# Copying the attention's output bank out first, moving two products between engines in a recurrent block, and making the second layer's memory fold beside attention

**Profile.** How to read it: one execution, slowest core, us unless ns; L and a number is a source line. 1 busy time by engine, 2 the same in 40 slices (tenths; PEclk the granted TensorE clock), 3 DMA queues, 4 the chain that set the end, 5 groups by cost and what they waited for, 6 DMA issues and landing times.

```text
span 2490.3 us, 33827 instructions; the slowest of 8 cores (2482.2 to 2490.3 us)
## 1 busy us (share of the span) xinstructions
PE 2113.8 (85%) x11708; PEld 1070.0 (43%) x11904; DVE 1214.4 (49%) x1667; ACT 1064.1 (43%) x2141; POOL 418.1 (17%) x383
## 2 busy tenths in 40 slices
PE   0789656776788879989999999887689989999998
PEld 0334345553444335544444444443235544444443
DVE  2357657764355438941132114697669832132212
ACT  2524456663344447741132125565657631232111
POOL 3052286730000000000000000256510000000000
PEclk9899867668999989999999999998899999999999
DMA  9300132300413030036612323444530135512421
GB/s 188 100 1 1 27 125 86 97 24 26 93 35 70 33 118 1 3 75 110 119 60 68 68 51 92 104 77 91 104 119 1 35 68 111 110 52 62 75 43 60
DMA packets 39951, 173.10 MB, mean 70 GB/s; under 512 B 6300, under 2 KB 7388, under 8 KB 29416
## 3 DMA queue, kind: packets, MB, share of 16 engines
q0 software_dynamic: 18784, 95.97, 21.3%
q1 hardware_dynamic: 21000, 74.95, 8.9%
HBM read 247.30 MB, written 17.47 MB: 106 GB/s over the span
## 4 chain that ended last, share of the span: by engine, by line
PE 70%; DVE 12%; ACT 7%; issue 6%; DMA 2%; POOL 2%; DVEq 0%; SPq 0%; ACTq 0%; POOLq 0%
PE ps L95 68%; PE ps L99 3%; DVE xc L135 3%; DVE xcf L135 1%; DVE xc L152 1%; ACT junkb L113 1%; DMA posi<-positions 1%; DVE tmp L135 1%; DVE mxa L146 1%; DVE oa L135 1%; DMA xb<-x 1%; DVE nY L126 0%; ACT L113 0%; DMA fst<-wkv_r 0%; POOL qaug L157 0%
## 5 line engine op out<-in xcount | busy, mean ns | idle before, releaser
L95 PE MATMUL ps<-hT,w 128*128 128x512 bf16 x2758 | 612.6, 382 | 19.0 <-DVE actT L126 10.7
L95 PEld LDWEIGHTS ps<-hT,w 128*128 128x128 bf16 x2816 | 276.8, 98 | 352.9 <-issue 26.1
L126 DVE TENSOR_TENSOR actT<-sg,ps 128x512 bf16<-128x512 f32 x176 | 120.9, 688 | 482.1 <-PE ps L95 474.4
L113 ACT ACTIVATE sg<-ps 128x512 f32<-128x512 f32 x176 | 104.9, 597 | 487.6 <-PE ps L95 487.6
L95 PE MATMUL ps<-w,actT 128*128 128x512 bf16 x1376 | 304.3, 379 | 1.8 <-issue 0.2
L135 DVE SCALAR_TENSOR_TENSOR tmp<-ps,rs,gx 128x1024 f32<-128x1024 f32 x96 | 123.1, 1283 | 268.1 <-ACT rs L113 266.2
L169 POOL DMA_DIRECT2D w<-w_r x66 | 35.0, 532 | 1232.8 <-PE ps L95 1217.9
L95 PEld LDWEIGHTS ps<-w,actT 128*128 128x128 bf16 x1408 | 136.7, 98 | 159.7
L113 ACT ACTIVATE junkb<-ps 128x1024 bf16<-128x1024 f32 x96 | 98.4, 1025 | 239.8 <-PE ps L95 238.0
L95 PE MATMUL ps<-wo,mT 128*128 128x512 bf16 x493 | 120.7, 397 | 18.7 <-DVE tmp L135 14.3
L146 DVE TENSOR_REDUCE mxa<-ps 128x1 f32<-128x512 f32 (+3 forms) x160 | 94.1, 608 | 87.0 <-PE ps L95 86.5
(11 more groups left out here) (296 smaller groups left out, 3387.2 us busy)
## 6 DMA issues: line engine op xcount, KB each, us to landing
w<-w_r POOLq DMA_DIRECT2D x44, 1024.0 KB, 8.6
bc<-rows_d SPq DMA_DIRECT2D x16, 1280.0 KB, 5.9
w<-w_r POOLq DMA_DIRECT2D x22, 512.0 KB, 10.7
xb<-x SPq DMA_DIRECT2D x16, 512.0 KB, 9.0
x_sb<-x SPq DMA_DIRECT2D x16, 512.0 KB, 7.8
xs<-x_sb SPq DMA_DIRECT2D x16, 512.0 KB, 2.6
x_sb<-xs SPq DMA_DIRECT2D x16, 512.0 KB, 5.5
y<-x_sb SPq DMA_DIRECT2D x16, 512.0 KB, 2.6
```

Of the source, the lines that this page charges most:

```text
L95: ins = self.h.matmul(out, a, b, start=(start and i == 0), stop=(stop and i == n - 1))
L113: return self.h.activation(out=out, in_=in_, func=func, **kw)
L126: return self.h.tensor_tensor(out=out, in0=in0, in1=in1, op=op)
```

**Starting point.**

| | us |
|---|---|
| median of three runs | 2494.74 |
| lowest of the three | 2490.32 |
| the profiled execution's own time | 2491.67 |
| its span on the slowest core | 2490.3 |
| TensorE busy | 2113.8 (85%) |
| VectorE busy | 1214.4 (49%) |
| ScalarE busy | 1064.1 (43%) |
| GpSimd busy | 418.1 (17%) |
| chain that ended last | PE 70%, DVE 12%, ACT 7%, issue 6% |

**Task.**

```python
def gdn_mla_mixer(...):          # layer 0
    ...
    out_b = mla_attention(q_nope, q_pe, k_nope, k_pe, v_b).reshape(b_, t_, MLA_VW)
    return jnp.concatenate([out_a, out_b], axis=-1) @ w_out

def mla_attention(q_nope, q_pe, k_nope, k_pe, v):
    ...
        s = jnp.where(key_chunk[None, :] <= q_chunk[:, None], s, -jnp.inf)
        p = jax.nn.softmax(s, axis=-1).astype(v.dtype)
        return jnp.einsum("bhqk,bkhd->bqhd", p, v)
    ...

def rglru_mixer(h, w_in, conv_w, conv_b, gate_a_w, gate_a_b, gate_x_w, gate_x_b,
                a_param, w_out):  # layer 1
    b_, t_, _ = h.shape
    f32 = jnp.float32
    xb, yb = jnp.split(h @ w_in, 2, axis=-1)
    gate = jax.nn.gelu(yb)
    xb = causal_conv(xb, conv_w) + conv_b
    xr = xb.reshape(b_, t_, LRU_BLOCKS, LRU_BW)
    r = jax.nn.sigmoid((jnp.einsum("btnd,nde->btne", xr, gate_a_w)
                        .reshape(b_, t_, LRU_WIDTH) + gate_a_b).astype(f32))
    i = jax.nn.sigmoid((jnp.einsum("btnd,nde->btne", xr, gate_x_w)
                        .reshape(b_, t_, LRU_WIDTH) + gate_x_b).astype(f32))
    log_a = -LRU_C * r * jax.nn.softplus(-a_param.astype(f32))
    a = jnp.exp(log_a)
    u = jnp.sqrt(-jnp.expm1(2.0 * log_a)) * (i * xb.astype(f32))
    _, hs = lax.associative_scan(_lru_combine, (a, u), axis=1)
    return (hs.astype(h.dtype) * gate) @ w_out

def memory_cross_attention(h, mem_n, wq, wkv, wo):
    ...
    k, v = jnp.split(mem_n @ wkv, 2, axis=-1)
    ...
    s = jnp.einsum("bthd,bmhd->bhtm", q, k).astype(jnp.float32) * (XA_HD ** -0.5)
    p = jax.nn.softmax(s, axis=-1).astype(v.dtype)
    o = jnp.einsum("bhtm,bmhd->bthd", p, v).reshape(b_, t_, D_MODEL)
    return o @ wo

def reference(...):
    ...
    for layer in range(DEPTH):
        h = rmsnorm(x, g[0])
        y = (gdn_mla_mixer, rglru_mixer)[layer](h, ...)
        x = x + rmsnorm(y, g[1])
        x = x + rmsnorm(memory_cross_attention(rmsnorm(x, g[2]), mem_n, ...), g[3])
        x = x + rmsnorm(swiglu(rmsnorm(x, g[4]), ...), g[5])
    return x
```

**Patch.**

- In attention VectorE copies bank 6 to SBUF (tile "outs") as soon as a unit's last value product is done, and the normalising product then reads that copy. The next unit's first value product waits for the copy and for the logarithm of the sums, no longer for the product. The logarithm and its exponential share one tile.
- In the recurrent block the squared decay, which GpSimd made as a product a*a, is a second exponential on ScalarE with doubled constants (c2). The product of the scan's output and the gate goes from GpSimd to VectorE, one unit later in VectorE's order, and after the last unit.
- The fold of layer 1 is made in attention ahead of the fold of layer 0, with its own loads of weights; MS and MV are written to DRAM, the fold of layer 0 is then made into the same tiles, and layer 1 reads its own back when layer 0 is done. The fillers stand at steps 21 to 76 and 78 to 133. The recurrent block has no fold, no fold weights and no memory tile.
- Four tiles of x (5, 6, 7 and 15) are no longer overwritten in the recurrent block, and are not reloaded.

The diff, with renamings, name lists and the passing of the layer's number left out:

```diff
...
@@ -426,17 +426,20 @@
     for i in range(3):
         gain_sp(k, b["g"][i], "gain%d" % i, l, ng[l, i + 1, :])
     for t in range(16):
-        for e in xev(t):
-            sp.wait_ge(*e)
-        if t >= 4:
-            sp.wait_ge("xin%d" % (t % 4), l, t - 4)
-        sp.dma(k.x[:, t, :], xsrc[t * 128:(t + 1) * 128, :]).then_inc(k.landed("xin%d" % (t % 4), l, t), 16)
+        if t not in KEPT[l]:
+            for e in xev(t):
+                sp.wait_ge(*e)
+            before = [p for p in range(t % 4, t, 4) if p not in KEPT[l]]
+            if before:
+                sp.wait_ge("xin%d" % (t % 4), l, before[-1])
+            sp.dma(k.x[:, t, :], xsrc[t * 128:(t + 1) * 128, :]).then_inc(k.landed("xin%d" % (t % 4), l, t), 16)
         if t == 3:
             sp.wait_ge(*g3ev)
             gain_sp(k, b["g"][3], "gain3", ("ffn", l), ng[l, 4, :])
 
 
 XA_STEPS = range(-3, 19)
+KEPT = ((), (5, 6, 7, 15))
 
 
 def xa_pe(k, b, l, first, trfree, sev, mev, fill):
@@ -614,7 +617,8 @@
             dve.stt(b["tmp"][0][:, :], k.bank(Y1, 2), b["rs0"][:, i:i + 1], b["g"][0][:, :], ALU.mult,
                     ALU.mult).then_inc(k.up("d_t1", l, i))
             dve.wait_ge("d_t1", l, i)
-            dve.wait_ge("xin%d" % (i % 4), l, i)
+            if i not in KEPT[l]:
+                dve.wait_ge("xin%d" % (i % 4), l, i)
             dve.tt(k.x[:, i, :], k.x[:, i, :], b["tmp"][0][:, :], ALU.add).then_inc(k.up("d_a1", l, i))
 
 
@@ -2008,7 +2012,7 @@
     a["mx"] = [place(k, "mxa%d" % i, [4, 4], F32, 167 + i / 16.0) for i in range(2)]
     a["m1"] = [place(k, "m1a%d" % i, [4], F32, 167.125 + i / 16.0) for i in range(2)]
     a["nm"] = [place(k, "nma%d" % i, [4], BF16, 167.25 + i / 16.0) for i in range(2)]
-    a["lt"] = place(k, "lnsum", [512], F32, 203)
+    a["ob"] = place(k, "outs", [512], F32, 203)
     a["rc"] = place(k, "rcsum", [512], F32, 14)
     a["memT"] = place(k, "memT", [8, 256], BF16, 0)
     a["KT"] = place(k, "KT", [8, 256], BF16, 4)
@@ -2025,6 +2029,8 @@
 FIRST = [sum(4 * (q + 1) for q, _ in UNITS[:u]) for u in range(17)]
 FOLD = [("kv", j, 0, x) for j in range(4) for x in range(2)]
 FOLD += [("m", h, q, x) for h in range(4) for q in range(4) for x in range(2)]
+FOLD_AT = [(1, it, 21 + 2 * i if i < 8 else 37 + 5 * (i - 8) // 4) for i, it in enumerate(FOLD)]
+FOLD_AT += [(0, it, 78 + 2 * i if i < 8 else 95 + 5 * (i - 8) // 4) for i, it in enumerate(FOLD)]
 PROJ = [(tb, j) for tb in range(4) for j in range(12)]
 
 
@@ -2044,8 +2050,8 @@
         plan.append((48 + 2 * j, 0, ("proj", 3, j)))
     for i in range(2):
         plan.append((17 + i, 1, ("mem", i)))
-    for i, it in enumerate(FOLD):
-        plan.append((21 + 2 * i, 1, ("fold",) + it))
+    for l, it, step in FOLD_AT:
+        plan.append((step, 1, ("fold", l) + it))
     for j in range(12):
         add(-1, ("proj", 0, j))
     for step, _, item in sorted(plan, key=lambda p: (p[0], p[1])):
...
@@ -2136,7 +2142,9 @@
         t = item[1]
         ins = eng.copy(a["memT"][:, :, t * 128:(t + 1) * 128], k.bank_bf(2 + n % 2).rearrange("p (c t) -> p c t", t=128))
     else:
-        kind, j, q, x = item[1:]
+        l, kind, j, q, x = item[1:]
+        if l == 0 and kind == "m":
+            eng.wait_ge("spM%d" % (q // 2))
         if kind == "kv":
             dst = (a["KT"] if j < 2 else a["VT"])[:, 4 * (j % 2) + 2 * x:4 * (j % 2) + 2 * x + 2, :]
             ins = eng.copy(dst, bk.rearrange("p (c m) -> p c m", m=256))
@@ -2157,9 +2165,11 @@
     gain_sp(k, a["gm"], "gainm", "mem", dr["mem_norm"])
     for t in range(2):
         sp.dma(a["memt"][t][:, :], dr["mem"][t * 128:(t + 1) * 128, :]).then_inc(k.landed("memt%d" % t), 16)
-    for t in range(2):
-        sp.wait_ge(*fill_ev(("mem", t)))
-    sp.dma(dr["memT_d"].rearrange("p (c m) -> p c m", m=256), a["memT"][:, :, :]).then_inc(k.landed("memTd"), 16)
+    for i, (t, d) in enumerate((("MS", "ms_d"), ("MV", "mv_d"))):
+        for q in (2 * i, 2 * i + 1):
+            for x in range(2):
+                sp.wait_ge(*fill_ev(("fold", 1, "m", 3, q, x)))
+        sp.dma(dr[d].rearrange("p (c m) -> p c m", m=1024), b[t][:, :, :]).then_inc(k.landed("spM%d" % i), 16)
 
 
 def at_pool(k, f, g, a, b):
@@ -2170,18 +2180,19 @@
     pool.wait_ge("d_Y", 15, 0)
     pool.wait_ge("p_Q", 15, 1)
     pool.dma(a["wkv"][:, :, :], dr["wukv_r"].rearrange("p (c n) -> p c n", n=1024)).then_inc(k.landed("w_up", 1), 16)
-    for j in range(8):
-        if j < 2:
+    for n in range(16):
+        l, j = 1 - n // 8, n % 8
+        if n < 2:
             for t in range(2):
-                pool.wait_ge(*("p_fill", FILL_NO[("mem", t)]))
-        elif j < 6:
-            pool.wait_ge("p_fill", FILL_NO[("fold", "kv", j - 2, 0, 1)])
+                pool.wait_ge("p_fill", FILL_NO[("mem", t)])
         else:
-            pool.wait_ge("p_fill", FILL_NO[("fold", "m", j - 6, 3, 1)])
-        src = dr["wkv_r"][0, j] if j < 4 else dr["wqo_r"][0, j - 4]
+            lp, jp = 1 - (n - 2) // 8, (n - 2) % 8
+            last = ("kv", jp, 0, 1) if jp < 4 else ("m", jp - 4, 3, 1)
+            pool.wait_ge("p_fill", FILL_NO[("fold", lp) + last])
+        src = dr["wkv_r"][l, j] if j < 4 else dr["wqo_r"][l, j - 4]
         pool.dma(a["stage"][j % 2][:, :, :], src.rearrange("p (c n) -> p c n", n=512)).then_inc(
-            k.landed("fst%d" % (j % 2), 0, j), 16)
-        if j == 7:
+            k.landed("fst%d" % (j % 2), l, j), 16)
+        if n == 15:
             pool.wait_ge("p_fill", FILL_NO[("proj", 3, 11)])
             pool.dma(b["wo"][:, :, :], dr["e_w_out"][0].rearrange("(kc kp) n -> kp kc n", kp=128)).then_inc(
                 k.landed("wo", 0), 16)
@@ -2271,7 +2282,7 @@
     if kb == 0:
         pe.wait_ge(*fill_ev(("proj", q, 8)))
         if u >= 1:
-            pe.wait_ge("d_on", u - 1)
+            pe.wait_ge("d_ob", u - 1)
             pe.wait_ge("a_ln", u - 1)
     if kb >= 4 * q:
         pe.wait_ge(*fill_ev(("proj", q, 8 + kb - 4 * q)))
@@ -2334,12 +2345,10 @@
     def sums(u):
         act.wait_ge("p_pv", FIRST[u + 1] - 1)
         if u >= 1:
-            act.wait_ge("a_rc", u - 1)
-        act.act(a["lt"][:, :], k.bank(7), AF.Ln).then_inc(k.up("a_ln", u))
+            act.wait_ge("d_on", u - 1)
+        act.act(a["rc"][:, :], k.bank(7), AF.Ln).then_inc(k.up("a_ln", u))
         act.wait_ge("a_ln", u)
-        if u >= 1:
-            act.wait_ge("d_on", u - 1)
-        act.act(a["rc"][:, :], a["lt"][:, :], AF.Exp, scale=-1.0).then_inc(k.up("a_rc", u))
+        act.act(a["rc"][:, :], a["rc"][:, :], AF.Exp, scale=-1.0).then_inc(k.up("a_rc", u))
 
     for u in range(16):
         q, h = UNITS[u]
@@ -2391,15 +2400,24 @@
     for it in p1_items(0):
         at_p1_dve(k, a, it)
 
+    def out(u):
+        dve.wait_ge("p_pv", FIRST[u + 1] - 1)
+        if u >= 1:
+            dve.wait_ge("d_on", u - 1)
+        dve.copy(a["ob"][:, :], k.bank(6)).then_inc(k.up("d_ob", u))
+
     def on(u):
         q, h = UNITS[u]
+        dve.wait_ge("d_ob", u)
         dve.wait_ge("a_rc", u)
-        dve.tt(b["mT"][:, q // 2, 4 + h, (q % 2) * 512:(q % 2 + 1) * 512], k.bank(6), a["rc"][:, :], ALU.mult).then_inc(
-            k.up("d_on", u))
+        dve.tt(b["mT"][:, q // 2, 4 + h, (q % 2) * 512:(q % 2 + 1) * 512], a["ob"][:, :], a["rc"][:, :],
+               ALU.mult).then_inc(k.up("d_on", u))
 
     for u in range(16):
         nk = 4 * (UNITS[u][0] + 1)
         for kb in range(nk):
+            if kb == 0 and u >= 1:
+                out(u - 1)
             for it in at_plan(u, kb):
                 at_p1_dve(k, a, it)
             if kb == 0 and u >= 1:
...
@@ -2422,15 +2441,12 @@
     f["wx"] = [place(k, "wx%d" % i, [8, 256], BF16, 4 * i) for i in range(2)]
     f["wy"] = [place(k, "wy%d" % i, [8, 256], BF16, 8 + 4 * i) for i in range(2)]
     f["wg"] = [place(k, "wgt%d" % i, [2, 512], BF16, 16 + 2 * i) for i in range(2)]
-    f["stage"] = [place(k, "fsu%d" % i, [8, 512], BF16, 20 + 8 * i) for i in range(2)]
     f["xc"] = [[place(k, "xc%d_%d" % (i, c), [1024], F32, 36 + 8 * i + 4 * c) for c in range(2)] for i in range(3)]
-    f["KT"] = place(k, "KTu", [8, 256], BF16, 60)
-    f["VT"] = place(k, "VTu", [8, 256], BF16, 203)
     f["ti"] = [place(k, "ti%d" % c, [1024], F32, 159 + 4 * c) for c in range(2)]
     f["xcb"] = place(k, "xcb", [2, 1024], BF16, 167)
     f["om"] = [place(k, "om%d" % c, [1024], F32, 171 + 4 * c) for c in range(2)]
     f["a"] = [place(k, "a%d" % c, [1024], F32, 179 + 4 * c) for c in range(2)]
-    f["memT"] = place(k, "memTu", [8, 256], BF16, 131)
+    f["c2"] = place(k, "c2x", [8], F32, 66.40625)
     f["prow"] = place(k, "prowx", [D], F32, 32, parts=8)
     return f
 
...
@@ -2480,6 +2496,8 @@
     dve.ts(b["hba"][:, :], b["pcol"][:, :, 5], 0.5, None, ALU.mult)
     dve.ts(b["hbx_"][:, :], b["pcol"][:, :, 6], 0.5, None, ALU.mult)
     dve.wait_ge("lc", 1)
+    dve.ts(f["c2"][:, :], b["c1"][:, :], -8.0, None, ALU.mult).then_inc(k.up("pcol", "c2"))
+    dve.wait_ge("pcol", "c2")
```

(120 more changed lines are left out.)

**Forecast.** TensorE was taken to bound attention, VectorE the first four recurrent units, and the fold's chain the last four. Terms 18 - 6 - 21 - 6 = -15 us, leaned a little beyond for the clock, gave 2474 us, range 2446 to 2500.

**Effect.** Run time went down by 1.0%.

The changed kernel took 2466.58 us, a median of 6 runs (lowest 2465.24). The ratio to the kernel before is 0.9897, 95% interval 0.9879 to 0.9914: about 1.0% faster, some 25 us. Some runs of every kernel but one had a die at a lower clock and took 40 to 330 us longer; the ratios leave them out, while a plain median may hold them.

A forecast was written before the change was run, and what follows sets the result against it.

The forecast's parts named there:

- the copy's term: Attention: copying the output bank before the normalising product should give back about 8 us of the value product's idle time.
- The fold's cost in attention: Attention: 35.8 us of added matmuls, perhaps 10 us into existing holes; about 18 us growth after the bank copy's 8.
- 6 us in the first four units: Recurrent block, first four units, bound by VectorE: 1 to 2 us less a unit, 6 us in all.
- 21 us in the last four: Recurrent block, last four units: fold leaves the chain, ScalarE sets the pace, 109 us becomes 88, 21 us less.
- a quieter GpSimd: Recurrent block, first four units: without GpSimd's products and squares, scans should return nearly 2 us a unit.
- the 19.5 us that branch Y's matmuls idled on fold copies: Recurrent block, last four units: gate branch's matmuls idle 19.5 us, nearly all on fold copies, with the fold in the chain.
- ScalarE's pace: Last four units: two more exponentials of 1.24 us a unit; near 19 us without convolutions, 25 us with them.
- a gate product on VectorE: Recurrent block, first four units: VectorE gains two gate products a unit, about 2.4 us.
- The start of cross-attention: After the recurrent block: an earlier start, with four tiles fewer to reload, may add 6 us of gain.
- The lean on the clock: Whole kernel: fewer waits should keep the clock higher, so the forecast goes a little beyond the -15 us sum, to 2474 us.

**Why the prediction was right in its total and wrong in its parts.**

The prediction was a gain of about 20 us, to 2474 us within 2446 to 2500. The kernel took 2466.58 us, some 25 us less than before (ratio 0.9897, 0.9879 to 0.9914). The total held; the account of where it comes from did not, and that the total came so near is partly luck. Attention grew by 5.6 us and not by 18, and the recurrent units gave 33.6 us and not 27; against that, cross-attention gave 1.5 us and not 6, and the start of the block took 2.7 us more. (Stage lengths here and below are means over the eight cores of one profiled execution.)

**The main cause is the copy of the output bank.** Put alone into the kernel before, it gave a ratio of 0.9902 (0.9884 to 0.9920), all of the gain; taken out of the changed kernel, it left 0.9989 (0.9973 to 1.0005), none of it that can be told from noise. Attention went from 299.5 to 277.5 us with the copy alone, and from 322.9 to 304.0 us with the second layer's fold beside it: 22.0 and 18.9 us.

**The step that failed is the size of the copy's term.** The prediction gave it 8 us, reading 13.4 us as the part of a 24.2 us idle time that the bank's normalising product was answerable for, and leaving aside the 10.5 us that the profile put down to the next exponential. Nearly all of it belonged to one stall. TensorE and the engines around one change of unit before the change (timeline; start, length, instruction, idle before it and its releaser):

```profile
844.53 0.22 PE L95 MATMUL ps<-PTa,onesb 128*128 128x128 bf16 x1
...
845.02 0.38 PE L95 MATMUL ps<-qn,kn 128*128 128x512 bf16 x1
...
845.23 0.59 ACT L113 ACTIVATE lnsum<-ps 128x512 f32<-128x512 f32 x1
845.23 0.38 PE L95 MATMUL ps<-qaug,kaug 128*128 128x512 bf16 x1
845.29 0.69 DVE L146 TENSOR_REDUCE mxa<-ps 128x1 f32<-128x512 f32 x1 [2.58 <-PE ps L95]
845.97 0.63 ACT L113 ACTIVATE rcsum<-lnsum 128x512 f32<-128x512 f32 x1
846.50 0.58 ACT L113 ACTIVATE PTa<-ps 128x512 bf16<-128x512 f32 x1
846.70 0.69 DVE L126 TENSOR_TENSOR mT<-ps,rcsum 128x512 bf16<-128x512 f32 x1 [0.72 <-ACT rcsum L113]
...
847.64 0.38 PE L95 MATMUL ps<-PTa,Vt 128*128 128x512 bf16 x1 [2.03 <-DVE mT L126]
```

The last row-sum product of the unit starts at 844.53, and the next value product starts 0.25 us after VectorE's product ends at 847.39. Now a change of unit where the profile names another releaser:

```profile
675.74 0.69 DVE L126 TENSOR_TENSOR mT<-ps,rcsum 128x512 bf16<-128x512 f32 x1 [0.34 <-ACT rcsum L113]
676.01 0.60 ACT L113 ACTIVATE PTa<-ps 128x512 bf16<-128x512 f32 x1
...
676.68 0.38 PE L95 MATMUL ps<-PTa,Vt 128*128 128x512 bf16 x1 [1.28 <-ACT PTa L113]
```

The product ends at 676.43 and TensorE goes on at 676.68, again 0.25 us behind it. The exponential that the profile names ends at 676.61, is merely the nearer end, and belongs to the next key step, which this value product does not need. The value product starts 0.25 us after that product at all fifteen changes of unit, under either name and on every core. The fifteen idle times of the slowest core, read one by one from the timeline, are 1.21, 1.32, 0.70, 1.60, 1.28, 1.28, 1.43, 1.28, 1.27, 1.71, 1.71, 1.71, 2.31, 2.03 and 2.46 us and sum to 23.3 us. With the copy alone the same fifteen sum to 5.1 us, so some 18 of the 22.0 us are this stall. The other 4 us or so stand in TensorE's busy time, which fell from 246.5 to 242.3 us for the same matmuls, with a granted clock in attention of 0.959 before and 0.973 with the copy. The code says without a trace which wait ends last: at the start of a unit the value product waits for VectorE's product, for the logarithm and for its own exponential, and the last two are done at least 1.7 us before.

With the copy the same place looks like this (changed kernel):

```profile
858.65 0.22 PE L95 MATMUL ps<-PTa,onesb 128*128 128x128 bf16 x1
...
858.98 0.69 DVE L140 COPY outs<-ps 128x512 f32<-128x512 f32 x1 [0.66 <-PE ps L95]
...
859.59 0.68 DVE L146 TENSOR_REDUCE mxa<-ps 128x1 f32<-128x512 f32 x1
859.82 0.60 ACT L113 ACTIVATE rcsum<-ps 128x512 f32<-128x512 f32 x1
...
860.57 0.38 PE L95 MATMUL ps<-PTa,Vt 128*128 128x512 bf16 x1 [0.40 <-ACT rcsum L113]
```

The idle time is 0.40 us, and what ends it is the logarithm that frees the other bank. Two things did this, the copy in the place of the longer chain and its place in the order: the normalising product and the exponential ahead of it left TensorE's path, and the copy stands ahead of a 0.69 us reduction in VectorE's order. With the copy behind that reduction attention took 310.7 us in place of 304.0, so the order is worth 6.7 of the 18.9 us.

**The fold's cost in attention was right in size, and not by the working.** The prediction put 35.8 us of matmuls at 26 us net, since some 10 us would fall into TensorE's idle time. With the copy in place attention went from 277.5 to 304.0 us, 26.5 us. But the idle time hardly took any of it: from the kernel with the copy alone to the changed one TensorE's idle time in attention went from 35.2 to 34.5 us, and its busy time from 242.3 to 270.6 us. The fold's matmuls add 28 us of busy time and not 35.8: that was a sum of group times, and matmuls that follow each other overlap in the trace (the one at 845.02 in the first rows of this section is 0.38 us long, and the next starts 0.21 us later).

**The recurrent block gave more than forecast, but not by itself.** The prediction had 6 us in the first four units and 21 us in the last four. They gave 8.8 and 22.3 us, and the whole stretch from first scan to last went from 191.4 to 157.8 us. The two causes do not add up: the moved products alone changed nothing while the fold stayed in the chain (191.7 us), the fold's removal alone gave 20.7 us (170.7 us with both products back on GpSimd), and the products another 12.9 us once the fold was gone. The forecast that a quieter GpSimd returns nearly 2 us a unit on the scans of the first four units held: the second scan of each took 4.03 us before and 2.29 us after. The Trainium skill, SBUF — State Buffer, section "Who interferes with whom", states that a VectorE instruction with two SBUF inputs contends with a GpSimd instruction that reads SBUF. The scans agree: one that started 1.33 us behind GpSimd's product grew by 1.74 us, one that started just ahead of it kept its 2.35 us, and in the changed kernel, where nothing elementwise on GpSimd overlaps them, all sixteen took 2.29 to 2.35 us. Two smaller readings were off. Of the 19.5 us that branch Y's matmuls idled on fold copies, which the prediction read as the last four units', 8.2 us (behind the copies VTu and KTu) stand in the first four; the 21 us did not rest on it but on ScalarE's pace. And a gate product on VectorE took 1.43 us, not 1.2.

**The start of cross-attention was wrong in size, and the start of the block was left out.** An earlier cross-attention and four tiles fewer to reload were to add 6 us. The hand-over got 1.5 us shorter, and so did all from the last scan to the end. The way from the first tap of the convolution to the first scan got 2.7 us longer, and there the 4 MB of the two folded matrices, MS and MV, come back just when the weights of the third unit are due. With the read-back put off until the third unit's branch Y was done, that stretch was 34.6 us in place of 40.6, and TensorE's wait on those weights on core 7 1.0 in place of 7.8 us. The prediction had left this transfer out. Against the kernel before its price is less sure, as the other kernels with the early read-back needed 37.2 to 39.7 us and the kernel before 37.9.

**The lean on the clock.** The prediction went a little beyond its sum because fewer waits should keep the clock higher. In attention and in the cross-attention and feed-forward part behind it that is what the traces show: the granted clock went from 0.959 to 0.972 and from 0.984 to 0.989. In the recurrent units it did not rise (0.914 and 0.911).

**So the moved fold and the moved products cancel.** From the kernel with the copy alone to the changed one, attention starts 2.5 us later and takes 27.6 us more, the parts behind it 1.6 us more and the start of the block 3.4 us more; the units take 32.8 us less and the rest 1.4 us less. That leaves 0.8 us of a mean span (2459.2 against 2458.4), and the ratios agree (0.9897 against 0.9902 for the copy alone). The two need each other: with the copy in place, moving the products alone gave 0.9899, moving the fold alone 0.9939, which is a loss of some 9 us against the copy alone. The prediction thought that the bank copy would only soften the price of moving the fold; it was the gain, and the rest paid for itself and no more. With the read-back of the matrices put off the ratio was 0.9875 (0.9854 to 0.9895), so the rest may be worth some 7 us when that transfer does not stand in its way; the interval overlaps that of the copy alone, so this is not shown.

When the products were moved and the fold stayed, the last four units took 92.2 us against 85.4 with the copy alone. That ScalarE's longer chain and the fold copies held each other up there is argued from the order of the work and not shown by a run of its own.

**What to carry to other kernels.**

Where an accumulation bank is freed by a chain over two engines, sum the idle time of the consumer at every turn of the loop, whatever name stands behind it: the releaser that a profile names may merely be the end that lies nearest, and one stall may be booked under several. A constant distance from the true releaser's end to the start that follows (0.25 us here, at all fifteen changes of unit) tells it from a coincidence. Moving work from a stage bound by waits to a stage bound by a full engine is worth only the wait it ends there less the busy time it adds here, and idle time here need not take any of it in (0.7 of 28 us in this case); test each half of such a change alone, since a bundle's total can be right when its account is not.

**What the runs showed of the hardware beyond what was expected.**

The scan on VectorE is lengthened by GpSimd's elementwise product also in its form with a carried start value, from 2.35 to as much as 4.03 us with both products back on GpSimd. The order decides which side pays: when the scan started 0.1 us ahead of the product it kept its 2.35 us. And in the changed kernel, where SyncE reads back 4 MB at the end of layer 0, 0.5 MB weight loads issued by GpSimd took up to 12.9 us to land, where they took at most 5.9 us with the read-back put off, and held TensorE 7.8 us on one core; the time from first tap to first scan differed between cores by 9 us in that kernel (35.2 to 44.3 us), and in the kernel before by 4.4 us. TensorE's clock took a share of the copy's gain: with the same matmuls and less waiting, the granted clock in attention was 0.973 in place of 0.959, and TensorE's busy time there 4.2 us shorter.
